# A recurrent mixer's modulation parts: four of the ten sums moved into the units of the recurrence

## The diff under test

Parts 6 to 9 get another place and another time. Their two half matrices go to the memory of `YH` and `YL` (named `YF` for the purpose), which hold the mixer's outputs later. Part 6 is summed in the second half of the values, ahead of the split that follows its first tile; parts 7, 8 and 9 are summed in halves in units 0 to 5, each half behind the weight split of its unit. TensorE's sums over partitions of parts 6 to 9 are done in units 0, 2, 4 and 6, through bank 0. The loads of parts 6 to 9 are issued ahead of weight tiles 9, 17, 19 and 21. In the first half of the values no part stands between the second split and the copies out of banks 0 and 2.

```diff
-MOD_SUMS = ((), (4,), (5,), (6,), (7,), (8,), (9,))
+MOD_SUMS = ((), (4,), (5,), (), (), (), ())
...
+        with nc.sbuf_tensor("YF", [128, 4096], F32) as YF:
+            pass
         YH, YL = sb("YH", [128, 2048], F32R), sb("YL", [128, 2048], F32R)
...
+        MDEFER = [YF[:, 0:2048], YF[:, 2048:4096]]
...
                 if n >= 12:
                     sp.wait_ge(*mm.at("out", 7))
+                elif n >= 6:
+                    sp.wait_ge(*trn.at("mod_cols", c - 1))
                 elif n >= 4:
-                    sp.wait_ge(*vec.at("mod_sums", c - 2))
+                    pass
...
-                w = MRAW[n % 4] if n < 12 else MLATE[n - 12]
+                w = MRAW[n] if n < 4 else MDEFER[n % 2] if n < 12 else MLATE[n - 12]
...
             for i in range(7, len(items)):
-                if 8 <= i < 12:
-                    load_mod(2 * i - 12)
-                    load_mod(2 * i - 11)
+                if i in (9, 17, 19, 21):
+                    c = {9: 6, 17: 7, 19: 8, 21: 9}[i]
+                    load_mod(2 * c - 8)
+                    load_mod(2 * c - 7)
...
             def mod_sums(c):
-                acc = MACC[c % 2]
-                b = banks.next(pe, RING, "mod_cols", c) if c < 8 else banks.hold(pe, (3, 0)[c - 8], "mod_cols", c)
+                acc = MACC[c % 2] if c < 6 else MDEFER[0][:, 0:512]
+                b = banks.next(pe, RING, "mod_cols", c) if c < 6 else banks.hold(pe, 0, "mod_cols", c)
                 pe.wait_ge(*vec.at("mod_sums", c))
...
                 for u in range(8):
                     unit_scores(u)
+                    if u % 2 == 0:
+                        mod_sums(6 + u // 2)
...
-                    ac.wait_ge(*vec.at("mod_sums", 9))
+                    ac.wait_ge(*vec.at("mod_sums", 5))
...
-                def mod_tiles(c):
+                def mod_tiles(c, begin=0, last=4):
+                    places = MRAW[2 * c - 8:2 * c - 6] if c < 6 else MDEFER
+                    tiles = [w.rearrange("p (k n) -> p k n", k=4) for w in places]
+                    if begin == 0:
+                        for half in range(2):
+                            n = 2 * c - 8 + half
+                            ve.wait_ge(s_mod[n % 4], 16 * (n // 4 + 1))
+                    for k in range(begin, last):
...
+                    if last < 4:
+                        return
...
                 for c in range(2):
                     for half in range(2):
                         take()
-                        mod_tiles(5 + 2 * c + half)
+                        if half == 0:
+                            mod_tiles(5 + c)
...
                 take()
-                mod_tiles(9)
...
                     unit_state(u)
+                    if u % 2 == 0:
+                        mod_cols(6 + u // 2)
...
                         take()
+                        if u < 6:
+                            mod_tiles(7 + u // 2, 2 * (u % 2), 2 * (u % 2) + 2)
```

More of the change, by code:

```diff
@@ L2301, in mod_tiles @@
                             else:
-                                ve.wait_ge(vec.sem, vec.n - 1)
+                                ve.wait_ge(*(vec.last() if k == begin else (vec.sem, vec.n - 1)))
                                 x = ve.scalar_tensor_tensor(w[:, 0, :], w[:, k, :], cs[:, 4 * half + k, 0:1], w[:, 0, :], MUL,
@@ L2305, in mod_tiles @@
                             x.then_inc(*vec())
+                    if last < 4:
+                        return
                     ve.wait_ge(*vec.last())
-                    if c >= 6:
-                        ve.wait_ge(*trn.at("mod_cols", c - 2))
-                    ve.tensor_tensor(MACC[c % 2], tiles[0][:, 0, :], tiles[1][:, 0, :], ADD).then_inc(*vec("mod_sums", c))
+                    acc = MACC[c % 2] if c < 6 else MDEFER[0][:, 0:512]
+                    ve.tensor_tensor(acc, tiles[0][:, 0, :], tiles[1][:, 0, :], ADD).then_inc(*vec("mod_sums", c))
                 def normalized(v):
```

## The computation

```python
mod = jax.nn.silu(c) @ w_mod[i] + b_mod[i]
sh1, sc1, g1, sh2, sc2, g2 = jnp.split(mod[:, None, :], N_MOD, axis=-1)
...
h_lat = modulate(x_lat, norm1_g[i], sh1, sc1)
h_ctx = modulate(x_ctx, norm1_g[i], csh1, csc1)
y_lat, y_ctx = hgrn2_mixer(h_lat, h_ctx, ...)      # q, v, zf, zb, g = split(h @ w_in, 5)
x_lat = x_lat + g1 * y_lat
h2_lat = modulate(x_lat, norm2_g[i], sh2, sc2).reshape(-1, d)
ff_lat = moe_ffn(h2_lat, ...)
x_lat = x_lat + g2 * ff_lat.reshape(x_lat.shape)
```

## Baseline

| what | value |
|---|---|
| time, median of 3 runs | 1935.74 us (1933.56 to 1939.13) |
| the profiled execution | 1934.09 us, span 1932.5 us |
| TensorE matmuls busy | 1879.7 us, 97% of the span |
| VectorE busy | 1313.7 us, 68% |
| ScalarE busy | 1027.9 us, 53% |
| HBM read | 354.96 MB, 185 GB/s over the span |

### Its profile

The page is one execution under the profiler, slowest core; times in us unless marked ns, Lnnn a source line. Parts: engine busy times, 40 slices in busy tenths (PEclk is TensorE's granted clock), DMA queues, the critical chain, the costliest instruction groups (busy, mean ns, idle before and its releaser), DMA issues.

```text
span 1932.5 us, 26732 instructions
## 1 busy us (share of the span) xinstructions
PE 1879.7 (97%) x11060; PEld 1608.9 (83%) x11060; DVE 1313.7 (68%) x1659; ACT 1027.9 (53%) x1243; POOL 5.0 (0%) x7
## 2 busy tenths in 40 slices
PE   9899999999999999999999999998999999999998
PEld 7688897788888888888968888896888898888886
DVE  3877778788885567765876666666666684667664
ACT  3437766767764555444426444565544554655442
POOL 0000000000000000000000000000000000000000
PEclk9999999999999999999999999999999999999999
DMA  8952226999945345656453555542455555346552
GB/s 315 340 186 66 66 76 226 362 317 313 310 150 193 132 153 164 206 185 206 138 159 128 200 195 178 192 137 88 153 196 196 175 196 195 133 132 195 199 193 76
DMA packets 232115, 358.47 MB, mean 185 GB/s; under 512 B 8090, under 2 KB 180027, under 8 KB 231740
## 3 DMA queue, kind: packets, MB, share of 16 engines
q1 hardware_dynamic: 231266, 356.50, 54.9%
q10 hardware_dynamic: 730, 0.27, 0.1%
HBM read 354.96 MB, written 1.79 MB: 185 GB/s over the span
## 4 chain that ended last, share of the span: by engine, by line
PE 87%; DVE 7%; ACT 3%; issue 1%; DMA 1%; SPq 0%; POOL 0%; ACTq 0%; DVEq 0%
PE bank L647 13%; PE bank L648 13%; PE bank L649 13%; PE bank L702 12%; PE bank L707 6%; PE bank L684 6%; PE bank L686 6%; PE bank L685 6%; DVE wlo L2070 2%; PE bank L943 1%; ACT whi L1505 1%; DVE ARENA L2790 1%; PE bank L1070 1%; PE bank L764 1%; PE bank L920 1%
## 5 line engine op out<-in xcount | busy, mean ns | idle before, releaser
L2070 DVE TENSOR_TENSOR wlo<-raw,whi 128x2048 fp32r<-128x2048 f32 x282 | 644.7, 2292 | 183.3 <-ACT whi L1505 181.7
L1505 ACT CAST whi<-raw 128x2048 fp32r<-128x2048 f32 x282 | 536.5, 1908 | 163.1 <-PE bank L649 114.1
L647 PE MATMUL bank<-whi,YH 128*128 128x512 f32 x816 | 322.0, 395 | 6.5 <-DVE YL L2594 4.3
L648 PE MATMUL bank<-wlo,YH 128*128 128x512 f32 x816 | 319.7, 392 | 0.0
L649 PE MATMUL bank<-whi,YL 128*128 128x512 f32 x816 | 319.2, 391 | 0.0
L684 PE MATMUL bank<-HH,whi 128*128 128x256 f32 (+1 forms) x928 | 283.5, 306 | 1.3 <-POOL HL L2976 0.9
L686 PE MATMUL bank<-HH,wlo 128*128 128x256 f32 (+1 forms) x928 | 276.2, 298 | 0.0
L685 PE MATMUL bank<-HL,whi 128*128 128x256 f32 (+1 forms) x928 | 276.1, 297 | 0.0
L702 PE MATMUL bank<-HH,whi 128*128 128x512 f32 x1024 | 245.2, 390 | 2.4 <-DVE HH L2176 1.9
L702 PEld LDWEIGHTS bank<-HH,whi 128*128 128x128 f32 x1024 | 191.0, 188 | 44.6 <-DVE HH L2176 4.2
L647 PEld LDWEIGHTS bank<-whi,YH 128*128 128x128 f32 x816 | 154.4, 189 | 39.6 <-DVE YL L2594 6.4
(11 more groups left out here) (405 smaller groups left out, 2072.4 us busy)
## 6 DMA issues: line engine op xcount, KB each, us to landing
raw<-in_ffn_w SPq DMA_DIRECT2D x128, 1024.0 KB, 5.4
raw<-in_ret_w_in SPq DMA_DIRECT2D x48, 1024.0 KB, 5.3
ARENA<-in_w_mod SPq DMA_DIRECT2D x23, 1024.0 KB, 8.7
raw<-in_hg_w_in SPq DMA_DIRECT2D x20, 1024.0 KB, 8.4
raw<-in_ret_w_out SPq DMA_DIRECT2D x16, 1024.0 KB, 4.9
raw<-in_moe_w_gate SPq DMA_DIRECT2D x26, 512.0 KB, 5.1
raw<-in_moe_w_up SPq DMA_DIRECT2D x26, 512.0 KB, 6.3
raw<-in_moe_w_down SPq DMA_DIRECT2D x12, 1024.0 KB, 7.8
```

What stands on the lines that cost most here:

```text
L647: pe.matmul(ps, lh, rh, start=start, stop=False)
L648: pe.matmul(ps, lh, rl, start=False, stop=False)
L1505: ac.copy(whi[i % NS][:, :], raw[place[i]][:, :]).then_inc(*whi_("w", i))
L2070: ve.tensor_tensor(wlo[i % NS][:, :], raw[place[i]][:, :], f32(whi[i % NS][:, :]), SUB).then_inc(*wlv("w", i))
```

## Forecast, written ahead of the run

TensorE was taken to bound this stretch. Waits of 11 and 3.5 us plus 0.8 for matmuls made 15.3 us a pair, 46 in three, less 8: 38 us slower, 1973 us, between 1961 and 1985.

## On the chip

New time over old: 1.0269, so slower.

The changed kernel took 1987.06 us (median of 4 runs, 1982.3 to 1996.1) against 1937.17 us of the kernel before in the same comparison: a ratio of 1.0269, 95% interval 1.0252 to 1.0287, so slower by about 2.7%, some 50 us. The profiled execution has a span of 1985.8 us against 1932.5.

The account below looks back on a forecast made before the run.

Parts of the forecast that it names:

- The copy: Ahead of the units: without part 6 before the first value copies, second projection about 5.5 us earlier, first unit some 8.
- The transfer: Units 0, 2, 4: VectorE waits 10.8 us for three megabytes, weight load and part halves; TensorE loses 11 us.
- The second half: Unit after each such wait: the part's second half (3.3 us) and bank 0's copy-out delay the part matmuls 3.5 us.
- The other way out: Units: with matrices in memory when asked for, half parts mostly fill VectorE's idle, about 4 us a unit: 1931 us; faster 0.06.
- The sum: Units 0 to 5: 15.3 us more a pair, 46 us in three pairs, less 8 won ahead: 38 us slower.

## Afterwards

### Why the prediction was right in its direction and too low in its size

The forecast was 1973 us with a range up to 1985; it became 1987.06 against 1937.17, 50 us slower. The main cause is the one the forecast named: the matrices of parts 7, 8 and 9 are issued only behind the weight load that waits for VectorE's own split, and VectorE needs them at once. It stands for 32.8 us in three waits (10.80 us in the first), and TensorE, which needs the copies of the transposed keys that VectorE makes afterwards, for 33.5 us. With these loads issued one weight tile earlier and nothing else changed the kernel took 1949.24 us, and this wait of TensorE was 0.6 us. So about 38 of the 50 us hang on the place of these three parts' loads in the queue.

Step by step:

- The copy. Taking part 6 from in front of the first value copies was to start the next projection 5.5 us earlier. TensorE's wait there fell from 8.4 to 2.9 us, which is 5.5. With the small matmuls of four parts gone from there as well, the first unit was to start 8 us earlier; its scores began at 136.24 instead of 143.73 us, 7.5 earlier. With part 6 alone moved behind these copies in the kernel before, it took 1931.45 us against 1936.39. Right, and not given back later there.
- The transfer. The weight load and the two halves of a part, three megabytes, were to take 10.8 us from issue to use, read from a place of the kernel before where two such loads and a weight load stood in a row. VectorE waited 10.80 us in the first unit, and TensorE 11.2 in the mean of three waits (33.5 / 3), where 11 were forecast. Right.
- The second half. The next unit's part sums (TensorE's sum of a part over the partitions) were to wait 3.5 us for the rest of the part and the copy out of bank 0. The waits were 3.57 us at the most and 7.8 in three, 2.6 in the mean, because TensorE itself came late to them: its transposes ahead of the sums began 1.83 us behind the start of VectorE's split in the first pair and 3.95 in the second, where the wait was 1.45. With the earlier loads they were 10.7 us in three, 3.6 each. Right in its mechanism, a little too large in the changed kernel.
- The other way out. With the matrices in memory when asked for, the half parts were mostly to fill VectorE's idle time, for 1931 us. With the loads one weight tile earlier they were in memory, and it took 1949.24 us: the waits for the part sums and the slow matmuls behind them stay. So that case was priced too low by 18 us.
- The sum. This is the step that failed. A pair of units was to cost 15.3 us more: two waits and 0.8 us of moved matmuls. The loads of parts 7, 8 and 9 were issued at 157.13, 212.61 and 267.40 us, so the pairs took 55.5 and 54.8 us, against 34.8 from the split at 160.34 to the one two units on, at 195.15, before: 20 us more a pair. From the first unit's scores to the first addition of the mixer's output to `X` the profiled executions took 225.8 and, before, 164.4 us: 61.4 more, where three pairs were to cost 46. What the sum left out is the state in which a wait leaves TensorE. Behind both waits of a pair the granted clock stood at 0.50 (1.2 GHz instead of 2.4): the chunk states took 2.05 and 1.72 us instead of 1.05 and 1.17, and twelve projection matmuls behind the part sums took 5.3 us (192.32 to 197.59) instead of 2.8 (162.98 to 165.80 in a unit of the kernel before). TensorE was busy 1894.7 us with the work that took 1879.7: 15.0 us, three pairs of 5, about the 15.4 that were missing.

That this time is on the path, and that the waits bring it about, is shown in part. The kernel with the earlier loads had 10.4 us of extra busy time in its slowest execution (1890.1 against 1879.7). When its three remaining waits of 3.6 us were filled whole with matmuls of a zero matrix, the granted clock stayed at 1.00 behind the first two, and the time fell from 1949.24 to 1943.42 us, though VectorE's copies came no earlier behind their splits. Behind the third the clock fell to 0.50 with no idle time ahead of it (258 to 260 us), where TensorE had run products of one and of 16 columns. A fill of the changed kernel that left 1.12 us idle in the second wait kept the clock up only behind the first; its profiled execution took 6.5 us less in the units, while the median was only 2.7 us lower (1984.34), for stretches ahead of and behind the units took longer. So of the clock's share some 6 us of the 10.4 are shown in the one kernel; for the changed kernel the 15.0 us are read from the busy time, and no run takes them out whole.

The Trainium skill says ("TensorE: Matmul & The Clock Gate", Part 1, on the clock gate) that the throttled state is the default and that activity releases it. The traces here agree: in the changed kernel the granted clock was 0.50 behind a wait, from 193 to 197 us, and 1.00 from 199 us, after some us of matmuls.

The kernel before had the sign of it. The first matmul behind its 8.4 us wait had a record of 0.77 us and the next ones of 0.63, where the same matmuls ahead of it took 0.39. The forecast counted that wait's length and not the matmuls behind it.

What remains with the earlier loads is 13 us over the kernel before and 18 us over the 1931.45 us with the early copy alone. The profiled executions of these two kernels say what it is made of: the span is 21.8 us longer (1950.5 against 1928.7), of which 10.7 are TensorE's waits for the part sums and 9.8 longer busy time for the same matmuls (1890.1 against 1880.3). Both profiles are single executions, and the first is the slowest of its four. With TensorE's part sums behind the chunk states as well, the waits fell from 10.7 to 5.8 us and the time to 1943.65 us. So the place of these sums accounts for some 6 us. What is left there over the early copy alone are 5.8 us of waits and a longer busy time again (15.1 us in the slowest of its ten executions); no run takes these out.

### What to carry to other kernels

Before work is moved to a later place, look up where the load that feeds it stands in the queue, and what the load ahead of it waits for: a load that is released by the instruction just ahead of its own consumer is waited for in its whole length (here 10.8 us). Price a new wait of TensorE with the matmuls behind it at half clock, as they can be read behind a wait that the kernel already has (here 0.63 us instead of 0.39 behind the wait of 8.4 us). A gain that is won in one step (here 5 us by moving one part behind a copy) is worth measuring alone before more is moved along with it.

### What the runs showed of the hardware

The granted clock also went to 0.50 after waits much shorter than the long one: after 1.12 us of idle time in the changed kernel with filled waits and after 2.09 us in the one with the later part sums. In the latter it read 0.69 in the stretch from 180 us and 0.50 in those from 182 and from 186 us, while TensorE was busy. The length of the idle time alone does not say whether the clock falls: 1.61 us left ahead of the chunk states in the changed kernel with filled waits did not bring it down (1.00 from 277 to 287 us), and with the earlier loads and filled waits it fell once with none (0.50 from 258 to 260 us).

The cost also differs from one execution to the next. Behind the same wait of 2.90 us for the first value copies, the granted clock stayed at 1.00 in one profiled execution (86 to 100 us, with the earlier loads and filled waits), and the matmuls took 0.63 us in another (from 90.0 us on, with the early copy alone). The ten executions of the kernel with the later part sums lay between 1939.06 and 1951.65 us with mean clocks from 0.989 to 0.983, and the five of the kernel with filled waits between 1941.85 and 1947.88, with 0.993 to 0.989.
